# The order of the last ten product steps of four norm stages: the sample step moves ahead of a tile's step

**Profiler page.** One profiled execution on the slowest core, in us unless ns is written; L12 is line 12 of the kernel. 1 busy time (PEld: TensorE's weight loads), 2 busy tenths in 40 slices (PEclk: granted clock), 3 DMA queues, 4 the chain that ended last, 5 costly groups with the idle time before them and its releaser, 6 DMA issues.

```text
span 1541.5 us, 24277 instructions
## 1 busy us (share of the span) xinstructions
PE 1470.3 (95%) x9372; PEld 1304.2 (85%) x9372; DVE 909.0 (59%) x1734; ACT 561.9 (36%) x1062; POOL 60.3 (4%) x90
## 2 busy tenths in 40 slices
PE   7999898999999999999999999989999999999995
PEld 6888666689999999778798888768999999998784
DVE  4644254486666666544731877765766666664536
ACT  3212276333333333432225333541433333343231
POOL 1012200010000000000100100110100000000000
PEclk9999999999999999999999999989999999999998
DMA  5235324732222221643421211451232222314211
GB/s 194 93 103 170 103 83 119 195 89 84 82 82 82 82 82 54 212 148 134 147 70 56 82 55 55 129 198 55 60 85 80 80 80 80 82 54 134 88 63 62
DMA packets 153912, 153.56 MB, mean 100 GB/s; under 512 B 12375, under 2 KB 123223, under 8 KB 153383
## 3 DMA queue, kind: packets, MB, share of 16 engines
q1 hardware_dynamic: 149938, 139.54, 29.9%
q0 software_dynamic: 3904, 13.07, 2.4%
HBM read 140.76 MB, written 21.91 MB: 106 GB/s over the span
## 4 chain that ended last, share of the span: by engine, by line
PE 87%; DVE 7%; ACT 3%; issue 2%; POOL 1%; DMA 0%; SPq 0%; ACTq 0%; DVEq 0%; POOLq 0%
PE ps L705 70%; PE ps L716 5%; PE ps L686 3%; PE ps L1076 2%; PE ps L780 1%; PE ps L814 1%; ACT w_hi L1216 1%; DVE x_reg L1808 1%; ACT attn_side L1202 1%; DVE w_lo L1594 1%; PE ps L997 1%; POOL w_lo L2198 1%; DVE x_reg L1790 1%; DVE ln_stats L1797 1%; DVE x_reg L1812 1%
## 5 line engine op out<-in xcount | busy, mean ns | idle before, releaser
L705 PE MATMUL ps<-xh_reg,w_hi 128*128 128x288 f32 x1552 | 462.8, 298 | 6.6 <-POOL w_lo L2198 3.5
L705 PE MATMUL ps<-xh_reg,w_lo 128*128 128x288 f32 x1552 | 458.7, 296 | 0.0
L705 PE MATMUL ps<-xl_reg,w_hi 128*128 128x288 f32 x1552 | 458.6, 295 | 0.0
L705 PE MATMUL ps<-w_hi,xh_reg 128*128 128x512 f32 x768 | 307.9, 401 | 7.9 <-DVE xl_reg L1849 3.4
L705 PE MATMUL ps<-w_hi,xl_reg 128*128 128x512 f32 x768 | 301.7, 393 | 0.0
L705 PE MATMUL ps<-w_lo,xh_reg 128*128 128x512 f32 x768 | 301.4, 392 | 0.0
L705 PEld LDWEIGHTS ps<-xh_reg,w_hi 128*128 128x128 f32 x1552 | 292.8, 189 | 8.7 <-issue 6.2
L705 PEld LDWEIGHTS ps<-xl_reg,w_hi 128*128 128x128 f32 x1552 | 292.9, 189 | 0.0
L705 PEld LDWEIGHTS ps<-xh_reg,w_lo 128*128 128x128 f32 x1552 | 292.7, 189 | 0.0
L1594 DVE TENSOR_TENSOR w_lo<-raw,w_hi 128x2048 fp32r<-128x2048 f32 (+1 forms) x51 | 111.4, 2184 | 241.7 <-ACT w_hi L1216 241.7
L705 PEld LDWEIGHTS ps<-w_hi,xh_reg 128*128 128x128 f32 x768 | 145.8, 190 | 40.1 <-issue 7.2
(11 more groups left out here) (207 smaller groups left out, 1455.8 us busy)
## 6 DMA issues: line engine op xcount, KB each, us to landing
raw<-in_ffn_w_up SPq DMA_DIRECT2D x88, 512.0 KB, 5.0
raw<-in_ffn_w_down SPq DMA_DIRECT2D x40, 512.0 KB, 4.7
raw<-in_attn_w_in SPq DMA_DIRECT2D x24, 512.0 KB, 4.8
raw<-in_gla_w_in SPq DMA_DIRECT2D x24, 512.0 KB, 4.5
out_swa_s<-in_state_swa_kv SPq DMA_DIRECT2D x16, 496.0 KB, 6.5
x_reg<-in_x_prompt SPq DMA_DIRECT2D x8, 512.0 KB, 9.0
raw<-in_gla_w_out SPq DMA_DIRECT2D x8, 512.0 KB, 4.8
out_swa_p<-arena POOLq DMA_DIRECT2D x18, 128.0 KB, 3.3
```

The source lines that it names most:

```text
L705: mm = pe.matmul(out, lhs(i, a), rhs(i, b), start=first and i == 0 and a + b == 0, stop=last and i == ks - 1 and a == 1)
```

**Timings so far.**

- time, median of 3 runs (lowest, highest): 1542.05 us (1542.04, 1544.41)
- the profiled execution: its own time, its span: 1543.65 us, 1541.5 us
- granted TensorE clock over the span: 0.986 of full speed
- busy: TensorE products, weight loads: 1470.3 us (95%), 1304.2 us (85%)
- busy: VectorE, ScalarE, GpSimd: 909.0 us (59%), 561.9 us (36%), 60.3 us (4%)
- chain that ended last, by engine: TensorE 87%, VectorE 7%, ScalarE 3%, issue 2%, GpSimd 1%

**Computes.**

```python
x <- layer_norm(ALPHA * x + o @ w_out)                     # mix of layer 0: o has 512 features
x <- layer_norm(ALPHA * x + (silu(gate) * val) @ w_down)   # feed-forward, 2816 features
x <- layer_norm(ALPHA * x + y @ w_out)                     # mix of layer 1 (GLA), 1024 features
x <- layer_norm(ALPHA * x + (silu(gate) * val) @ w_down)   # feed-forward
```

**Patch.** In the order of the ten steps, the sample rows' step of the second last unit, (0, 4), goes from eighth to seventh place and the last unit's step of tile 2, (1, 2), from seventh to eighth. It holds for all four stages. What is done in a step stays the same; the turns of tiles 0, 1 and 2 stay behind the fifth, seventh and ninth step (`TURN_STEPS` counts from the end), whichever those are, and `freed` and VectorE's residuals follow the new order.

```diff
-PAIR = [(0, 0), (0, 1), (1, 0), (0, 2), (1, 1), (0, 3), (1, 2), (0, 4), (1, 3), (1, 4)]
+PAIR = [(0, 0), (0, 1), (1, 0), (0, 2), (1, 1), (0, 3), (0, 4), (1, 2), (1, 3), (1, 4)]
```

**Outcome.** Change in run time: +0.53%.

| | before | after |
|---|---|---|
| time, median of 5 runs (lowest, highest) | 1542.05 us (1541.99, 1546.43) | 1553.65 us (1550.05, 1554.23) |
| ratio, 95% interval | | 1.0053 [1.0035, 1.0072] |
| profiled execution: its own time, its span | 1543.65, 1541.5 us | 1550.05, 1548.0 us |
| granted clock over the span | 0.986 | 0.984 |
| the same two kernels later, side by side on one chip, 15 and 10 runs: medians | 1546.31 us | 1551.58 us |

The kernel is slower, by 0.53 and 0.41% in the two measurements. The ratio is an estimate over all runs, not the quotient of the two medians (that would be 1.0075 and 1.0034). Two executions of one and the same kernel lie up to 8 us apart here: 46 runs of the kernel before, on two chips, took 1541.05 to 1549.32 us.

The account below looks back on a forecast made before the run. TensorE was taken to bound the kernel, with a relay between engines setting the end of the four norm stages. The terms 1.9 + 2.1 + 1.4 + 0.5 = 5.9 us, nothing gained against them, gave 1547.9 us, range 1545.6 to 1549.6.

Parts of the forecast that it names:

- The relay: Norm stage ends: the earlier freed slot gains nothing, as ScalarE takes tile 2's later square root before rounding the next weights.
- The way to end not slower: Rounding released by the sample step alone, relay starting 2.4 earlier, about 1540 us; chances: faster 0.03, same 0.08.
- The sizes of the second and third stage: Second and third norm stage: later rounding handed on through GpSimd, about +1.9 us and +2.0, perhaps 2.4; summed as 2.1.
- The wait of TensorE itself: Norm stages: GpSimd makes the low half of the next stage's first weights, and TensorE waits for it; no separate size.
- The last stage: Last norm stage: tile 2's step 1.86 us later leaves VectorE a gap of 1.4 that goes to the end.
- The first stage: First norm stage: VectorE is full already, so 0.5 us was allowed.

**Why the prediction had the mechanism and its size right and the time wrong.**

**The main cause.** Tile 2's last step ends later in each of the four norm stages, and everything behind it in that stage waits: about 6.4 us. Per stage, from the start of tile 0's turn to the first product of the next stage (in the last stage from the first of the ten steps to the moment when GpSimd has issued the last prompt tile's store), in us:

| stage | before | changed | changed, gaps filled | predicted | path measured |
|---|---|---|---|---|---|
| first | 17.54 | 18.37 | 18.38 | +0.5 | +0.84 |
| second | 14.86 | 16.84 | 16.85 | +1.9 | +1.99 |
| third | 16.00 | 18.82 | 18.18 | +2.1 | +2.18 |
| last | 24.88 | 26.30 | 26.30 | +1.4 | +1.42 |
| sum | | | | +5.9 | +6.43 |

The column with the gaps filled is the changed kernel with extra, unused products ahead of tile 2's turn; there the clock stayed at its full level at the ends of the first three stages, so its difference from before, where these stages ran at the full level too, is the bare path. On one chip, beside 15 runs of the kernel before, the changed kernel's ratio was 1.0041 [1.0026, 1.0055], which is 6.3 us of 1546.31.

**The relay: right.** The prediction said that the slot freed earlier would be worth nothing, because ScalarE's program has tile 2's square root ahead of the rounding. So it was: in the second stage the sample step was done at 757.44, the rounding began at 761.62, directly behind the root at 761.42, GpSimd followed at 763.66 and TensorE's first product at 768.62. The way to end not slower that the prediction priced, rounding released by the sample step alone, didn't happen.

**The sizes of the second and third stage: right in sum, partly by luck.** The prediction had the rounding 1.9 to 2.0 us later in the second stage and 2.0 to 2.4 in the third, handed on unchanged through GpSimd. Counted from the start of tile 0's turn it was 1.69 and (with the gaps filled) 1.90 later. GpSimd's operation made up the rest: in all eight traces it took 4.83 to 4.89 us in a stage with the new order and 4.55 to 4.58 in one with the old, a term that the prediction didn't have.

**The wait of TensorE itself: missed, and harmless in the sum.** The prediction had TensorE waiting for GpSimd at the end of a stage. In the changed kernel it stands first at tile 2's turn, 2.44, 3.80 and 2.44 us, and only 0.67 and 0.49 for GpSimd afterwards in the first two stages. Both waits go back to tile 2's later step, so the sum is the same. In the third stage the low clock fell on the turn and the last step and made it 18.82 instead of 18.18.

**The last stage: right.** VectorE, without a gap before, got one of 1.31 us ahead of tile 2's residual, and 1.42 us reached the end. With the new order in the last stage alone the gap was 1.31 and the stage 1.41 us longer; its time, ratio 1.0006 [0.9993, 1.0020], is too coarse to show it.

**The first stage: mis-sized.** The prediction allowed 0.5 without working it out; it was 0.84, the same relay (tile 2's root, rounding, GpSimd, 0.67 us of TensorE waiting for it), where before the change VectorE's work on tile 2 had come last.

**The step that failed: from the sum to the time.** The prediction added 5.9 to 1542.05, a median of three runs, and took its range of 1545.6 to 1549.6 from doubts of the mechanism alone. Neither 1542.05 nor 1553.65 is a level that a few runs fix. Later runs of the same kernel before had medians of 1543.83 (31 runs) and 1546.31 (15 runs), between 1541.05 and 1549.32; the changed kernel's median was 1553.65 in five runs and 1551.58 in ten. So 11.6 us between the first two medians is the path's 6.4 and some 5 more, which fit a lower granted clock: it was 0.981 to 0.984 in the changed kernel's five runs and 0.986 in the profiled one of the kernel before. What such a difference is worth, the 46 later runs of the kernel before show: a mean of 1542.42 us at 0.986 (20 runs) and of 1546.92 at 0.983 (12 runs). The ratio measured first, 1.0053 [1.0035, 1.0072], includes the forecast 1.0038; the absolute range gave the scatter between executions no term at all.

**Where the scatter comes from.** Stretches at the low level of the granted clock (half of the full one, 1.2 instead of 2.4 GHz) fall on other places in each execution, also where the program is the same: one stretch of 144 products took 21.56 us in the trace of the kernel before and 19.32 in that of a kernel that is identical up to there, and a later one of 384 products 51.17 and 52.69. The Trainium skill, "TensorE: Matmul & The Clock Gate", section "What's actually happening", says that the activity window of the clock gate is free-running and doesn't reset when a kernel starts; these pairs agree with that.

**The rival that fell.** That the gaps opened by the change themselves cost several us by the clock was tested: with them filled the kernel took 1552.54 us beside 1551.58 of the changed one, on the same chip. In both traces of that kernel the low stretches at the ends of these stages were gone, and another fell on the 144 products behind the third stage. A smaller cost of that kind is left: in all three traces with the new order in the third stage and its gap open, a low stretch made that stage 0.6 to 0.8 us longer. The medians are too coarse for it, with intervals of some 2 us to either side, and whether the change brings more low stretches elsewhere stays open.

**What to carry to other kernels.**

Before putting a step earlier because it releases something, read the program order of the engine that is released: here the freed slot waited behind a square root whose own input the same swap had delayed. In a relay over several engines the step that counts is the one whose successors have the longest way to go, and a swap delays that step by the whole length of the other.

Forecast a small change as a difference or a ratio, and look first how far executions of one kernel lie apart: with 1541.05 to 1549.32 us for the same program, an effect of 0.4% is as large as the scatter. Ten runs beside fifteen on one chip gave it to about 0.15%; the stage's own duration, in two traces at the full clock, gave it to 0.1 us.

**What the runs showed of the hardware.**

Filling the gap on TensorE ahead of tile 2's turn with unused products kept the granted clock at 1.00 at the end of the third stage (0.60 over 4 us without) and didn't lengthen the stage, but gave nothing back: in both traces a low stretch came some 14 us later in the kernel's course.

A VectorE operation that reads two operands from SBUF waited out GpSimd's subtraction. In the second stage of the kernel before, its timeline has:

```profile
764.55 0.69 DVE L1797 BATCH_NORM_STATS2 ln_stats<-x_reg 128x6 f32<-128x512 f32 x1
...
766.58 2.28 DVE L1808 SCALAR_TENSOR_TENSOR x_reg<-x_reg,ln_mv,arena 128x1024 f32<-128x1024 f32 x1
```

GpSimd worked from 763.22 to 767.78; the second line took 2.28 us instead of 1.28, the first, with one operand, its usual 0.69. The Trainium skill, "SBUF — State Buffer", section "SBUF: two separate sides", says that VectorE, in an operation with two SBUF inputs, and GpSimd, in one that reads SBUF, share a port pair as an exclusive lock: the one that starts first holds it for its whole instruction and the other blocks. The trace agrees.

In the changed kernel GpSimd's subtraction seems to have waited in its turn. The timeline of VectorE in the second stage has:

```profile
762.82 1.29 DVE L1812 SCALAR_TENSOR_TENSOR x_reg<-x_reg,ln_sd,arena 128x1024 f32<-128x1024 f32 x1
```

GpSimd began at 763.66, while this operation with two SBUF operands was still running, and took 4.85 us. In the kernel before, the same operation had ended at 762.71, GpSimd began at 763.22 and took 4.55. The longer duration stands in every stage with the new order and in no other, in all eight traces; that the shared port is the reason was not tested by itself.
